# A hybrid attention layer on eight cores: at most four weight pieces in flight from the 101st on

## The chip, the cores and the metric

The kernel runs on all 8 cores of one Trainium2 chip. The metric is the device time of the slowest core in microseconds; the median of several runs counts.

## The reference

One decoder layer for 256 tokens of width 1024 in float32. Three token mixers work in parallel, and a gated sum of them is projected to the output:

```python
xn = rms_norm(x, norm_gain)
proj = xn @ w_in                       # 1024 x 11,840 columns
# y_a: gated linear attention, y_b: sparse attention with compressed blocks, y_m: memory attention
mkv = (rms_norm(mem, mem_norm_gain) @ w_mem_kv)
...
z = jnp.einsum('bscw,cwd->bscd', jnp.stack([y_a, y_b, y_m], axis=2), w_branch)
g = jax.nn.sigmoid(merge.reshape(B, S, N_BRANCH, D_MODEL))
mixed = jnp.sum(g * z, axis=2)
return x + mixed @ w_out
```

## The kernel before

Each core computes 32 of the 256 tokens and reads all the weights, some 80 MB, for them. The weights come as 148 pieces of about 512 KB (128 partitions x 1024 floats), in the fixed order of STREAM. SyncE issues one transfer for each piece into a ring of 17 slots, and waits before it only until TensorE has used the piece 17 places ahead. TensorE takes the pieces in the same order, waits for each one's landing, and does the other matmuls and transposes between them by a fixed plan. A landing is counted on the slot's own semaphore: 16 for a whole piece. The pieces from the 101st on are the last three of mgm and one of mgb (merge gates), mk1 (memory keys), za and zb (branch outputs), mv (memory values), zm and out, 48 in all.

Of the kernel before, what the change touches and what calls it, by code (L numbers as in the profile page):

```python
# [61 lines left out]
READ_XT = ("kv0", "kv1", "kv2", "gqk", "gg")  # L62

RAW_SLOTS = 17

STREAM = """
    ng*3 kv0*1 gg*1 ng*3 kv0*1 gg*1 ng*1 kv0*1 gg*2 ng*1 gg*3 kv0*1 gg*1 gqk*4 nq*2 gqk*2 nq*1 gqk*1 nq*2 gqk*1 nq*1
# [123 lines left out]
def layer(nc, io):  # L191
    ring_bank, ring_before = ring_plan()
    ctx = ExitStack()
    with ctx:
        def sb(name, shape, dt=F32):
            return ctx.enter_context(nc.sbuf_tensor(name, shape, dt))

        def sem(name):
            return ctx.enter_context(nc.semaphore(name))

        raw = sb("raw", [P, RAW_SLOTS, 2 * NCOL + max(LEAD.values())])

# [113 lines left out]
        alpha_in, sums_in, w2_in = (sem(n) for n in ("alpha_in", "sums_in", "w2_in"))  # L316
        raw_in = [sem(f"raw_in{i}") for i in range(RAW_SLOTS)]
        out_written = sem("out_written")
# [144 lines left out]
        def raw_piece(tick):  # L463
            return raw[:, tick % RAW_SLOTS, :]

        def raw_sem(tick):
            return raw_in[tick % RAW_SLOTS]

        def raw_value(tick):
            return (tick // RAW_SLOTS + 1) * 16  # L470

        block = ctx.enter_context(nc.Block())

        @block.sync
        def _(sp):
            def weights(tick):

                job, s = TICKS[tick]
                n = LEAD.get(job, 0)
                dst, arrived = raw_piece(tick)[:, 0:n + 2 * NCOL], raw_sem(tick)  # L480
                if tick >= RAW_SLOTS:
                    sp.wait_ge(piece_done.sem, piece_done.of(tick - RAW_SLOTS))
                if job.startswith("cmp"):
                    w1 = (io["w_cmp_k1"], io["w_cmp_v1"])[int(job[3])]
                    src = w1[0].rearrange("(c l) d f -> (l d) c f", l=2)[:, 4 * s:4 * s + 4, :]
                    sp.dma_start(dst.rearrange("p (c f) -> p c f", c=4), src).then_inc(arrived, 16)
                    return
                if job in ("mk0", "mk1", "mv"):
                    w, c0 = io["w_mem_kv"][0], {"mk0": 0, "mk1": NCOL, "mv": D}[job]
                elif job[0] == "z":  # L490
                    w, c0 = io["w_branch"][0, "abm".index(job[1])], 0
                elif job == "out":
                    w, c0 = io["w_out"][0], 0
                else:
                    w = io["w_in"][0]
                    c0 = {"kv0": C_NKV, "kv1": C_NKV + NCOL, "kv2": C_NKV + 2 * NCOL, "nq": C_NQ, "gqk": C_GQ,
                          "gv": C_GV, "gg": C_GG, "ng": C_NGATE, "mq": C_MQ, "mg": C_MG, "mga": C_MERGE,
                          "mgb": C_MERGE + D, "mgm": C_MERGE + 2 * D}[job]
                src = w.rearrange("(k p) n -> p k n", p=P)
                if PIECES[job] == 8:  # L500
                    sp.dma_start(dst, src[:, s, c0 - n:c0 + 2 * NCOL]).then_inc(arrived, 16)  # L501
                else:
                    sp.dma_start(dst.rearrange("p (k n) -> p k n", k=2), src[:, 2 * s:2 * s + 2, c0:c0 + NCOL]
                                 ).then_inc(arrived, 16)

            def x_load(t):
                sp.dma_start(xtok[:, t, :], io["x"][0, t * P:(t + 1) * P, :]).then_inc(x_in[t], 16)

            def rope_load():
                sp.dma_start(pos_i[:, 0:NT], io["positions"][0].rearrange("(t p) -> p t", p=P),  # L510
                             allow_slow_non_contiguous=True).then_inc(rope_in, 16)
                sp.dma_start(pos_i[:, NT:], io["own_positions"].unsqueeze(1)).then_inc(rope_in, 16)
                sp.dma_start(norm_row[:, 0:HALF], io["rope_inv"].unsqueeze(0)).then_inc(rope_in, 16)
                sp.dma_start(norm_row[:, HALF:HALF + HD], io["nsa_q_norm"][0].unsqueeze(0)).then_inc(rope_in, 16)
                sp.dma_start(norm_row[:, HALF + HD:], io["nsa_k_norm"][0].unsqueeze(0)).then_inc(rope_in, 16)

            def mask_load():
                sp.dma_start(masks[:, :], io["masks"]).then_inc(mask_in, 16)
                sp.dma_start(causal, io["causal"]).then_inc(mask_in, 16)

            def w2_load():
                for kind, name in enumerate(("w_cmp_k2", "w_cmp_v2")):
                    sp.dma_start(w2[:, kind, :, :], io[name][0].rearrange("(b f) d -> f b d", f=P)).then_inc(w2_in, 16)

            def alpha_load():
                sp.dma_start(walpha[0:RANK, :], io["w_gla_alpha"][0]).then_inc(alpha_in, 16)
                sp.dma_start(walpha[RANK:RANK + 1, :], io["b_gla_alpha"]).then_inc(alpha_in, 16)
                sp.dma_start(neg_row, io["not_past"]).then_inc(alpha_in, 16)
                sp.dma_start(pick[:, :], io["pick"]).then_inc(alpha_in, 16)

            def sums_load():
                sp.dma_start(sums[:, :, :], io["decay_sums"].rearrange("(t p) n -> p t n", p=P)).then_inc(sums_in, 16)

            def mem_load():
                sp.dma_start(memx[:, :, :], io["mem"][0].rearrange("(t p) n -> p t n", p=P)).then_inc(mem_in, 16)

            loads = {"x0": lambda: x_load(0), "x1": lambda: x_load(1), "rope": rope_load, "mask": mask_load,
                     "w2": w2_load, "alpha": alpha_load, "sums": sums_load, "mem": mem_load}

            sp.dma_start(xot[:, :, :], io["x_own"]).then_inc(xot_in, 16)  # L540
            sp.dma_start(vec[:, :], io["vectors"]).then_inc(vec_in, 16)
            for tick in range(NTICK):
                for name in [name for name in LOADS if LOADS[name] == tick]:
                    loads[name]()
                weights(tick)
            sp.wait_ge(final_done.sem, final_done.of())
            sp.dma_start(io["out"], result[:, :, :].rearrange("p c s -> p (c s)")).then_inc(out_written, 16)
            sp.wait_ge(out_written, 16)
# [1113 lines left out]
```

## Time and profile before

| | |
|---|---|
| median of 3 runs | 270.97 us (270.51 to 272.4) |
| profiled execution | 271.24 us, span of the slowest core 269.5 us |
| spans of the cores | 263.8 to 269.5 us, granted clock 0.920 to 0.949 |
| busy | PE 227.9 us (85%), PEld 134.7, DVE 63.1, ACT 59.7, POOL 22.1 |
| moved by DMA | 81.41 MB, mean 302 GB/s |
| chain that ended last | DMA 44%, PE 39%, SyncE's queue 10% of the span |
| a piece of w_out, issue to landing | 17.6 us in the median |

The busy shares are averages over the whole span. The DMA share is that of the core's 16 transfer engines, and the chain names for each stretch what released it.

### The profile page before, as it was taken

How to read it: one execution, taken by the hardware profiler on the slowest of the kernel's cores; microseconds unless marked ns; L12 is line 12 of the kernel's file. 1: busy time of each engine (PE TensorE's matmuls, PEld its weight loads, DVE VectorE, ACT ScalarE, POOL GpSimd, SP SyncE). 2: the span in 40 equal slices, each digit the busy share in tenths (PEclk: the TensorE clock that was granted, in tenths of full speed). 3: DMA queues.
4: the chain of work that ended last, by engine and by line, in shares of the span. 5: the costliest groups of instructions: out<-in, count | busy, mean ns of one | idle time of the engine just before them, and what ended most of it. 6: DMA issues, size and time to landing. Idle time of an engine off the chain costs nothing.

```text
span 269.5 us, 4435 instructions; the slowest of 8 cores (263.8 to 269.5 us)
## 1 busy us (share of the span) xinstructions
PE 227.9 (85%) x1834; PEld 134.7 (50%) x1834; DVE 63.1 (23%) x143; ACT 59.7 (22%) x145; POOL 22.1 (8%) x34
## 2 busy tenths in 40 slices
PE   1399987999998697998689999989999997937564
PEld 1174433666645343643146579667668664702121
DVE  2130030970132005020502763461010012210100
ACT  3430044830102007160323350421033022000000
POOL 3000005565000000000000600000000000000000
PEclk9999999999999799999979997999999999895775
DMA  6999999999999999999999999799999999999970
GB/s 163 293 320 316 310 321 321 313 330 319 310 296 272 312 316 319 296 333 328 340 333 321 289 300 304 231 281 333 312 322 339 325 289 348 314 297 360 348 279 33
DMA packets 29485, 81.41 MB, mean 302 GB/s; under 512 B 3632, under 2 KB 8456, under 8 KB 29465
## 3 DMA queue, kind: packets, MB, share of 16 engines
q1 hardware_dynamic: 29465, 81.13, 94.6%
q8 instruction: 15, 0.25, 0.4%
q14 instruction: 5, 0.04, 0.0%
HBM read 80.98 MB, written 0.13 MB: 301 GB/s over the span
## 4 chain that ended last, share of the span: by engine, by line
DMA 44%; PE 39%; SPq 10%; ACT 2%; DVE 2%; issue 2%; DVEq 0%; ACTq 0%
DMA raw<-in_w_in 18%; PE ps L628 11%; PE ps L598 8%; DMA memx<-in_mem 7%; DMA raw<-in_w_mem_kv 7%; DMA raw<-in_w_out 6%; PE ps L615 6%; DMA raw<-in_w_cmp_v 6%; SPq L501 5%; PE ps L621 4%; PE ps L560 3%; PE ps L702 2%; ACT share_l L935 1%; PE ps L705 1%; PE ps L611 1%
## 5 line engine op out<-in xcount | busy, mean ns | idle before, releaser
L621 PE MATMUL ps<-raw,xt 128*128 128x512 f32 x96 | 46.5, 629 | 5.7 <-DMA raw<-in_w_in 5.5
L598 PE MATMUL ps<-raw,xo 128*32 128x256 f32 x512 | 39.2, 401 | 13.1 <-DMA raw<-in_w_in 13.1
L621 PEld LDWEIGHTS ps<-raw,xt 128*128 128x128 f32 x96 | 18.3, 200 | 27.7 <-issue 27.0
L628 PE MATMUL ps<-xt,raw 128*128 128x256 f32 x128 | 29.5, 384 | 0.0
L598 PEld LDWEIGHTS ps<-raw,xo 128*32 128x32 f32 x512 | 13.4, 110 | 30.3 <-DMA raw<-in_w_in 11.7
L628 PEld LDWEIGHTS ps<-xt,raw 128*128 128x128 f32 x128 | 23.7, 190 | 5.5 <-issue 2.5
L615 PE MATMUL ps<-xt,raw 128*128 128x256 f32 x64 | 16.0, 392 | 0.0
L615 PEld LDWEIGHTS ps<-xt,raw 128*128 128x128 f32 x64 | 11.5, 189 | 2.8 <-issue 1.6
L1530 POOL TENSOR_TENSOR share_b<-share_c,vect 64x480 f32<-64x480 f32 x8 | 11.8, 1472 | 8.6 <-ACT share_c L1001 6.0
L934 ACT ACT_TABLE_LOAD x6 | 7.7, 1283 | 20.0 <-DVE share_k L1196 19.0
L598 PE MATMUL ps<-raw,share_b 128*32 128x256 f32 x128 | 9.0, 395 | 3.5 <-DMA raw<-in_w_mem_kv 3.5
L1208 DVE TENSOR_REDUCE ssk<-squares 128x4 f32<-128x256 f32 x7 | 2.9, 416 | 37.9 <-ACT vs L985 29.9
L598 PE MATMUL ps<-raw,yt_m 128*32 128x256 f32 x64 | 7.1, 573 | 3.2 <-DMA raw<-in_w_branch 2.7
L598 PE MATMUL ps<-raw,acct 128*32 128x256 f32 x64 | 6.9, 554 | 2.7 <-DMA raw<-in_w_out 2.2
L635 PE MATMUL ps<-raw,share_b 128*64 128x128 f32 x128 | 8.4, 278 | 0.5 <-DMA raw<-in_w_cmp_v 0.5
L1536 POOL TENSOR_TENSOR share_d<-qgo,gexp 128x640 f32<-128x640 f32 x1 | 1.5, 1531 | 85.5 <-ACT gexp L935 85.5
L1412 DVE COPY share_c<-ps 128x512 f32<-128x512 f32 x2 | 1.4, 692 | 30.6 <-PE ps L628 30.6
L635 PEld LDWEIGHTS ps<-raw,share_b 128*64 128x64 f32 x128 | 6.8, 136 | 3.0 <-issue 2.2
L935 ACT ACTIVATE squares<-ps 128x256 f32<-128x256 f32 x7 | 2.8, 393 | 23.4 <-PE ps L621 15.9
L1096 ACT COPY share_c<-ps 128x512 f32<-128x512 f32 x2 | 1.2, 588 | 29.5 <-PE ps L628 29.5
L598 PEld LDWEIGHTS ps<-raw,share_b 128*32 128x32 f32 x128 | 3.6, 109 | 6.7 <-DMA raw<-in_w_mem_kv 4.5
L1237 DVE TENSOR_TENSOR rdup<-rope_a,rsk 128x256 f32<-128x256 f32 (+1 forms) x7 | 5.6, 806 | 1.7 <-issue 1.5
(240 smaller groups left out, 266.0 us busy)
## 6 DMA issues: line engine op xcount, KB each, us to landing
raw<-in_w_in SPq DMA_DIRECT2D x76, 512.0 KB, 17.1
raw<-in_w_branch SPq DMA_DIRECT2D x24, 512.0 KB, 18.1
raw<-in_w_mem_kv SPq DMA_DIRECT2D x16, 512.0 KB, 17.7
raw<-in_w_in SPq DMA_DIRECT2D x8, 536.0 KB, 12.3
raw<-in_w_in SPq DMA_DIRECT2D x8, 520.0 KB, 14.0
raw<-in_w_out SPq DMA_DIRECT2D x8, 512.0 KB, 17.6
raw<-in_w_cmp_k SPq DMA_DIRECT2D x4, 512.0 KB, 13.1
raw<-in_w_cmp_v SPq DMA_DIRECT2D x4, 512.0 KB, 14.2
```

Source lines behind the costliest of these rows:

```text
L501: sp.dma_start(dst, src[:, s, c0 - n:c0 + 2 * NCOL]).then_inc(arrived, 16)
L560: ins = pe.transpose(bank[0:m, n * k:(n + 1) * k], src, ident[0:k, 0:k])
L598: ins = pe.matmul(own_bank(job)[j * TO:(j + 1) * TO, 0:OC], st, w[:, j * OC:(j + 1) * OC], start=first, stop=last, skip_group_check=True)
L615: ins = pe.matmul(o, w[:, NCOL + m * P:NCOL + (m + 1) * P], xt[:, s, :], start=first and m % 2 == 0, stop=last, skip_group_check=True)
L621: ins = pe.matmul(tall_bank(t), xt[:, 2 * s + d, t * P:(t + 1) * P], w[:, d, :], start=first and d == 0, stop=last and d == 1)
L628: ins = pe.matmul(o, w[:, d, m * P:(m + 1) * P], xt[:, 2 * s + d, :], start=first and d == 0 and m % 2 == 0, stop=last and d == 1, skip_gr ...
L635: ins = pe.matmul(own_bank(job)[u * HD:(u + 1) * HD, 0:P], blocks[:, int(job[3]), 4 * s + c, :], w[:, c, u * P:(u + 1) * P], start=first a ...
L702: pe.matmul(o, loga[:, 1, c], sums[:, 1, :], start=True, stop=False, skip_group_check=True)
L934: act.preload_act_table_set(loaded[0])
L935: return act.activation(out_, in_, func, **kw)
L1237: tt(rdup[:, n % 2, 0:c * OC].rearrange("p (g c d) -> p g c d", g=NKV, c=c), src, r, ALU.mult).then_inc(finish_done.sem, 1)
L1530: tt(dst[:, :, 0:NCMP, :], src, pe_, ALU.add).then_inc(cmp_blocks_done.sem, 1)
```

## The change

From piece 100 on (counted from 0), SyncE also waits, before it issues a piece, until the piece four places ahead has landed whole. The order of the pieces, the ring and all other work are as before.

```diff
 RAW_SLOTS = 17
+CLOSE_FROM, AHEAD = 100, 4
...
                 if tick >= RAW_SLOTS:
                     sp.wait_ge(piece_done.sem, piece_done.of(tick - RAW_SLOTS))
+
+                if tick >= CLOSE_FROM:
+                    sp.wait_ge(raw_sem(tick - AHEAD), raw_value(tick - AHEAD))
```

## Rows read from the trace of the kernel before

**Rows 1.** The chain that ended last, its end: start us, us, what.
```profile
219.93 1.82 PE ps L598 x29
221.75 19.82 DMA raw<-in_w_mem_kv
...
247.56 16.98 DMA raw<-in_w_out
264.53 0.04 issue
```

**Rows 2.** Stages of core 5: busy time and count of each engine, clock, DMA share, GB/s.
```profile
180.00:200.00 20.00, 20.00 (x162) 14.60 (x164) 2.12 (x4) 1.70 (x6) 0.00 (x0) 1.00 0.99 322
220.00:240.00 20.00, 14.71 (x178) 9.97 (x173) 4.67 (x10) 3.10 (x6) 0.00 (x0) 0.91 0.97 302
240.00:255.00 15.00, 9.41 (x82) 2.85 (x82) 1.17 (x4) 0.37 (x1) 0.00 (x0) 0.67 1.01 355
255.00:269.50 14.50, 8.28 (x68) 2.58 (x68) 0.76 (x2) 0.75 (x2) 0.00 (x0) 0.62 0.46 169
```

**Rows 3.** Timeline of SyncE's queue: start us, us, transfers issued.
```profile
170.45 0.33 SPq L501 DMA_DIRECT2D raw<-in_w_in  x1
...
235.38 13.42 SPq L501 DMA_DIRECT2D raw<-in_w_out  x8
```

## The prediction

> Where the change acts, the kernel is bound by its weight stream, with TensorE close behind. From 180 us to 255 us the transfer engines are busy for 97 to 101% of the time in these rows, at 302 to 355 GB/s [rows 2], and the chain that ended last runs through the transfer of a memory piece (19.82 us) and of an output piece (16.98 us) [rows 1]. A 512 KB piece takes 1.6 us at 330 GB/s, so a flight of about 17 us means some ten pieces in flight. That is a queue, not a latency that the end pays for.
>
> The change shortens this queue from about ten pieces to four. It removes no byte and adds a second wait on SyncE, which is no bottleneck. A piece will be issued later and should land at nearly the same time: four pieces are 6.4 us of work, three of them still cover 4.8 us while the next one is issued, and an issue takes 0.33 us alone and 13.42 us for eight, 1.7 us each with their waits [rows 3]. TensorE is full between 180 and 220 us [rows 2] with pieces landed ahead of it, so a landing that moves by a microsecond costs nothing there. The final 5.0 us behind the last landing at 264.53 us [rows 1] stay.
>
> A small gain is possible at the end. From 255 us to the last landing 169 GB/s x 14.5 us = 2.45 MB move in 9.5 us, 258 GB/s against 355 just before [rows 2]: by my estimate some engines finish about 2.6 us before the last. If four pieces keep the sixteen engines in step, and the slow ones get the bandwidth that the fast ones leave, up to that much comes back; I count 1.2 us of it. Against it: an engine that runs ahead now starves.
>
> The strongest way to the other side: every landing waits for the slowest engine, and with four pieces the gap until the next issue empties the others; 4% of the 85 us from 180 to 264.5 us would be 3.4 us, giving 274.4 us.
>
> 270.97 - 1.2 = 269.8 us, with a range of 266.4 to 273.8 us. Chances: faster by over 1% 0.28, within 1% 0.50, slower by over 1% 0.22.

## The result and the profile after

The changed kernel is slower: its runs stand at 1.0106 times those of the kernel before, with a 95% interval of 1.0066 to 1.0145. That is 2.9 us of 271 us. The medians are 275.01 us (five runs, 273.95 to 282.4) and 271.03 us (five runs, 270.51 to 279.79); two of the later and one of the earlier runs had a die at a lower clock and are left out of the ratio. The profiled execution took 275.01 us with a slowest span of 273.2 us; the forecast range ended at 273.8 us.

The end of the chain that ended last, changed kernel, core 6 (start us, us, what); it answers to [rows 1].

```profile
211.02 3.65 PE ps L632 x16
214.67 0.29 PE ps L602
214.96 5.35 DMA raw<-in_w_branch
220.31 0.02 issue
220.33 0.02 SPq L486
220.35 0.03 issue
220.38 6.66 DMA raw<-in_w_mem_kv
227.03 0.02 issue
227.05 0.02 SPq L486
...
232.67 10.23 DMA raw<-in_w_mem_kv
...
254.80 6.92 DMA raw<-in_w_out
261.73 0.02 issue
261.74 0.02 SPq L486
261.76 0.03 issue
261.79 6.53 DMA raw<-in_w_out
268.32 0.04 issue
```

Most flights in this chain now take 5.4 to 6.9 us, one 10.2 us, in place of 17 to 20 us, as four pieces in flight let one expect, but the end of one piece now releases the issue of the next (SPq L486). The last landing is at 268.32 us and was at 264.53 us; the tail behind it is 4.9 us and was 5.0 us. On these two cores, the slowest of each kernel, the whole loss lies ahead of the last landing; in the mean of all eight cores the tail grew as well, from 4.5 to 4.9 us.

The stages of the changed kernel, core 6, columns as in [rows 2]; the first row spans the beginning of the gate.

```profile
180.00:190.00 10.00, 10.00 (x81) 7.33 (x80) 1.11 (x3) 0.97 (x4) 0.00 (x0) 0.96 0.76 235
205.00:250.00 45.00, 35.91 (x338) 23.12 (x336) 5.35 (x12) 3.50 (x7) 0.00 (x0) 0.89 0.97 300
```

The same stretches of the kernel before, core 5.

```profile
180.00:190.00 10.00, 10.00 (x82) 7.20 (x80) 1.43 (x3) 1.11 (x5) 0.00 (x0) 1.00 1.00 322
205.00:250.00 45.00, 36.34 (x347) 23.41 (x346) 5.35 (x12) 3.51 (x7) 0.00 (x0) 0.89 1.00 324
```

Two things are seen. From 180 to 190 us the stream falls from 322 to 235 GB/s at a DMA share of 0.76: the queue runs down. From 205 to 250 us it stays at 300 in place of 324 GB/s, at nearly the same share. The mean of the eight cores says the same: a share of 0.90 in place of 0.99 from 180 to 190 us, and 308 in place of 327 GB/s from 205 to 250 us.

SyncE's own waits from 176 to 258 us: first core 0 of the changed kernel, then core 5 of the kernel before (engine line waited for: us in total, times, longest us).

```profile
SPq L486 <- DMA raw<-in_w_branch: 28.9, 24, 3.2
SPq L486 <- DMA raw<-in_w_mem_kv: 20.5, 13, 2.6
SPq L486 <- DMA raw<-in_w_in: 16.5, 7, 10.1
SPq L486 <- DMA raw<-in_w_out: 3.0, 3, 1.2
SPq L505 <- PE ps L602: 1.9, 7, 0.3
```

```profile
SPq L501 <- PE ps L598: 20.6, 23, 3.6
SPq L501 <- PE ps L628: 13.3, 6, 5.3
```

Before, a slot that TensorE had not yet given back held SyncE, with some ten pieces in flight. After, it is nearly always the landing of the piece four places ahead, the first time for 10.1 us.

Each piece has sixteen landings, one for each transfer engine. Read from the traces as the mean of the eight cores, in us from the start of each core's span. Pieces are counted from 0, and differences in the text are taken before rounding.

```
                       piece:     99    103    107    123    139    147
before   last of 16            185.3  191.6  197.9  224.3  251.1  262.3
         median                181.6  187.9  194.2  221.6  246.8  258.4
         last less first         6.3    5.7    5.8    5.7    9.7    9.0
changed  last of 16            184.1  190.3  198.1  225.2  252.2  264.8
         median                180.7  189.4  196.5  224.4  250.6  263.7
         last less first         5.7    1.6    2.4    2.0    2.1    2.0
```

The piece counts as landed at the last of the sixteen. Before, the first engine was 6 to 10 us, about four to six pieces, ahead of the last one, and the median engine about 3 to 4 us. The gate holds the first engine's lead to 2 or 3 us, by holding back the engines in front: the median engine ends 5.3 us later and the last one 2.6 us later. Of these 2.6 us, 1.5 us arise in the last eight pieces, which take the last engine 12.7 us in place of 11.2 us. The Trainium skill, DMA: Bandwidth & Descriptors, section "Why a DMA increments its semaphore by 16 and not by 1", says that a transfer runs on up to 16 engines that finish independently, and that only the full 16 means all has landed; the spread of 9.0 us at piece 147 agrees.

### The profile page after: what moved, and what is told of

Read it like the earlier page. It is cut to its first block, busy times and chain, and to the rows that moved or that the text cites. A ratio compares the mean times of both kernels' runs of the same rounds, so it can differ in the third digit from the quotient of the medians.

```text
span 273.2 us, 4483 instructions; the slowest of 8 cores (266.5 to 273.2 us)
## 1 busy us (share of the span) xinstructions
PE 225.5 (83%) x1834; PEld 133.9 (49%) x1834; DVE 63.0 (23%) x143; ACT 59.6 (22%) x145; POOL 22.1 (8%) x34
## 4 chain that ended last, share of the span: by engine, by line
DMA 48%; PE 35%; SPq 11%; ACT 2%; DVE 2%; issue 2%; DVEq 0%; ACTq 0%
DMA raw<-in_w_in 18%; PE ps L632 9%; DMA raw<-in_w_mem_kv 8%; DMA memx<-in_mem 7%; PE ps L602 6%; PE ps L619 6%; SPq L505 5%; DMA raw<-in_w_cmp_v 5%; DMA raw<-in_w_out 5%; DMA raw<-in_w_branch 4%; PE ps L625 4%; PE ps L564 4%; ACT share_l L939 1%; PE ps L706 1%; SPq L507 1%
## 5 line engine op out<-in xcount | busy, mean ns | idle before, releaser
L625 PE MATMUL ps<-raw,xt 128*128 128x512 f32 x96 | 44.6, 608 | 4.0 <-DMA raw<-in_w_in 3.7
L632 PE MATMUL ps<-xt,raw 128*128 128x256 f32 x128 | 30.1, 391 | 0.0
L625 PEld LDWEIGHTS ps<-raw,xt 128*128 128x128 f32 x96 | 17.7, 194 | 24.7 <-issue 24.0
L632 PEld LDWEIGHTS ps<-xt,raw 128*128 128x128 f32 x128 | 24.4, 195 | 5.6 <-issue 2.5
L619 PE MATMUL ps<-xt,raw 128*128 128x256 f32 x64 | 16.0, 392 | 0.0
L619 PEld LDWEIGHTS ps<-xt,raw 128*128 128x128 f32 x64 | 11.5, 189 | 2.8 <-issue 1.6
L602 PE MATMUL ps<-raw,acct 128*32 128x256 f32 x64 | 7.5, 551 | 4.9 <-DMA raw<-in_w_out 4.4
L602 PE MATMUL ps<-raw,yt_m 128*32 128x256 f32 x64 | 6.0, 486 | 3.9 <-DMA raw<-in_w_branch 3.4
L602 PEld LDWEIGHTS ps<-raw,acct 128*32 128x32 f32 x64 | 1.5, 128 | 10.3 <-DMA raw<-in_w_out 9.5
## 6 DMA issues: line engine op xcount, KB each, us to landing
raw<-in_w_cmp_k SPq DMA_DIRECT2D x4, 512.0 KB, 13.7
```

The costliest lines, as they stand in the source:

```text
L602: ins = pe.matmul(own_bank(job)[j * TO:(j + 1) * TO, 0:OC], st, w[:, j * OC:(j + 1) * OC], start=first, stop=last, skip_group_check=True)
L619: ins = pe.matmul(o, w[:, NCOL + m * P:NCOL + (m + 1) * P], xt[:, s, :], start=first and m % 2 == 0, stop=last, skip_group_check=True)
L625: ins = pe.matmul(tall_bank(t), xt[:, 2 * s + d, t * P:(t + 1) * P], w[:, d, :], start=first and d == 0, stop=last and d == 1)
L632: ins = pe.matmul(o, w[:, d, m * P:(m + 1) * P], xt[:, 2 * s + d, :], start=first and d == 0 and m % 2 == 0, stop=last and d == 1, skip_gr ...
```

## The experiments

Each verdict is a ratio to the kernel before on the same chip, with its 95% interval. Landings are told against the one trace of the kernel before. The variants' traces come from other chips, and at piece 90, before any gate from piece 100 on acts, their median engine is already 0.5 to 1.1 us later there (0.3 us in the changed kernel; 3.7 us in the last variant, whose chip was slower throughout).

**The gate on pieces 100 to 103 alone**

```diff
-                if tick >= CLOSE_FROM:
+                if CLOSE_FROM <= tick < CLOSE_FROM + 4:
```

> Only pieces 100 to 103 wait for the piece four places ahead; from 104 on the queue may fill again to its old depth. Theory A (each gated piece costs: engines that are done with their share stand idle until the slowest has landed its share and the next piece is issued; 44 of the 48 gated pieces are gone): within 0.5 us of the kernel before, and the spread between the first and the last of the sixteen landings of a piece grows again from about 2 us to over 6 us by the end. Theory B (the one emptying of the queue near 182 us, a slice at 94 GB/s, is the loss and the rest is even): as slow as the changed kernel, about 1.0% over before.

Measured: 1.0095 (1.0053 to 1.0136). The mean DMA share from 180 to 190 us is 0.81 (0.99 before). The median engine is 3.3 us late at piece 107 and 3.0 us late at piece 147. The spread grows again, from 2.7 us at piece 107 to 9.6 us at 147, and so the last engine ends 4.1 us late. Theory A falls as the only cause: four waits cost as much as forty-eight. Its word on the spread was right.

**One single wait, on piece 100**

```diff
-                if tick >= CLOSE_FROM:
+                if tick == CLOSE_FROM:
```

> Only piece 100 waits for piece 96; every other piece is issued as in the kernel before. Theory B1 (one stop of the issue costs: the queue, some ten pieces deep, must run down until the slowest engine has landed piece 96, and the engines that are ahead stand idle): the same 0.7 to 1.1% as with four gated pieces, with a slice well under 250 GB/s near 182 us. Theory B2 (each of the four waits has its part): about a quarter, 0.2 to 0.3%.

The first set of runs gave no interval. The second: 1.0044 (0.9984 to 1.0104), which leaves both expectations open by time alone. Its trace decides more: the median engine's landings of pieces 107 and 147 are both 3.0 us later than before, 2.0 us more than its lag at piece 90, and the last engine's landing of piece 147 is 3.0 us later. For B2 less than 1 us had been expected at piece 107. Core 6, SyncE's queue (start us, us, transfers issued), its wait, and the stages from 176 us:

```profile
174.20 0.53 SPq L507 DMA_DIRECT2D raw<-in_w_mem_kv  x1
183.43 3.50 SPq L505 DMA_DIRECT2D raw<-in_w_in  x4
```

```profile
SPq L486 <- DMA raw<-in_w_in: 8.6, 1, 8.6
```

```profile
176.00:180.00 4.00, 3.26 (x22) 2.60 (x23) 3.06 (x6) 1.57 (x4) 0.00 (x0) 1.00 0.99 275
180.00:184.00 4.00, 4.00 (x31) 2.89 (x29) 0.36 (x1) 0.00 (x0) 0.00 (x0) 1.00 0.89 281
184.00:188.00 4.00, 4.00 (x24) 3.25 (x20) 0.48 (x1) 0.98 (x4) 0.00 (x0) 1.00 0.66 189
188.00:192.00 4.00, 4.00 (x43) 2.84 (x43) 0.42 (x1) 0.00 (x0) 0.00 (x0) 1.00 0.98 279
```

One wait of 8.6 us, and the stream drops to 189 GB/s after it. Three pieces were still queued when SyncE went on at 183.43 us, but most engines had finished theirs: in this trace the number of packets under way falls from 15 at 183 us to 3 at 185.5 us and is 11 at 186 us. So on this core new data flows about 2.5 us after the issue, when the engines in front have run dry. On the eight cores of the changed kernel the first engine landed piece 100 between 3.0 and 3.4 us after its issue; less the 1.3 us that its share takes at the least, that is about 2 us by my estimate.

The slowest engine, meanwhile, went faster. From piece 96 to piece 99 its landings followed each other in 1.31 us in the mean of the cores, against 1.53 us before; the kernels with 4 and with 48 gated pieces show 1.33 and 1.35 us. On 20 of these 24 cores it was 1.21 to 1.27 us, which is what eight packets of 4,096 bytes at the median 159 ns come to. It did not last: with one wait the last landing of piece 103 is 0.1 us later than before, and that of piece 107 1.4 us. In the 12 us that begin 2 us after the landing of piece 96 such a packet took 206 to 208 ns in the mean in these three kernels, against 183 ns before.

**A gate that closes slowly: ten places from piece 70 on, four from piece 100**

```diff
-                if tick >= CLOSE_FROM:
-                    sp.wait_ge(raw_sem(tick - AHEAD), raw_value(tick - AHEAD))
+                if tick >= 70:
+                    ahead = max(AHEAD, 10 - (tick - 70) // 5)
+                    sp.wait_ge(raw_sem(tick - ahead), raw_value(tick - ahead))
```

> Gate from piece 70 with ten places ahead, closing to four places at piece 100 and staying there. Theory B1 (the abrupt stop costs): median engine's landing of piece 107 within 1 us of before, 0.3% over before at the end. Theory E (to bring the engines in step costs the same idle time whether at once or spread): median engine 2 to 3 us later at piece 107 and about 1% over before.

Measured: 1.0098 (1.0054 to 1.0142). An earlier set of runs gave 1.0036 (0.9892 to 1.0181), which tells nothing. Core 7, the stages from 180 us, and 205 to 250 us:

```profile
180.00:184.00 4.00, 4.00 (x29) 2.74 (x28) 0.48 (x1) 0.97 (x4) 0.00 (x0) 0.93 1.03 271
184.00:188.00 4.00, 4.00 (x35) 2.76 (x37) 0.43 (x1) 0.00 (x0) 0.00 (x0) 0.81 0.96 300
...
205.00:250.00 45.00, 40.22 (x342) 25.40 (x340) 5.35 (x12) 3.50 (x7) 0.00 (x0) 0.78 0.98 303
```

There is no deep drop any more: the lowest 4 us stretch of any core between 176 and 200 us has 216 GB/s, against 126 GB/s with the single wait. And yet the median engine is 3.0 us late at piece 107 (2.2 us in the changed kernel), 2.2 us more than its lag at piece 60. Theory E holds: what costs is to bring the engines in step, at once or spread, and not the shape of the stop.

**Eight places ahead in place of four**

```diff
-CLOSE_FROM, AHEAD = 100, 4
+CLOSE_FROM, AHEAD = 100, 8
```

> From piece 100 on, the wait is for the piece eight places ahead. Theory A: the first engine may run up to eight pieces ahead of the last, about 12 us, and the spread before the change was 6 to 10 us, so the wait hardly binds: within 0.4% of before. Theory B': any wait for a landing on SyncE costs its reissue: 48 waits of some 0.05 us, thus about 1% as in the changed kernel.

Measured: 0.9991 (0.9965 to 1.0017). The spread is 6.2 us at piece 107 and 6.0 us at piece 147. On the slowest core SyncE waited for landings 41 times from 176 to 258 us, 48.1 us in all. The same 48 waits on SyncE cost nothing where the front engines have room. That the wait as such costs is ruled out.

**Four places ahead from piece 17 on**

```diff
-CLOSE_FROM, AHEAD = 100, 4
+CLOSE_FROM, AHEAD = 17, 4
```

> The same wait for the piece four places ahead, but from piece 17 on: 131 gated pieces in place of 48. Theory A: the loss grows with the number of gated pieces, 2.7 times the 2.9 us of the changed kernel, thus about 8 us, 279 us; less where the stream is not the bound before 170 us. Theory B (one emptying): about 3 us as with 48 gated pieces. Theory C (only the last eight pieces lose, as the difference of the last landing grows from 1.1 us at piece 139 to 2.5 us at piece 147): about 3 us too.

Measured: 1.0194 (1.0147 to 1.0241), which is 5.3 us over 272.1 us: less than the 8 us of theory A, more than the 3 us of B and C. The last landing is 7.0 us late and the median engine 8.9 us. There was no stop near 182 us, and still the median engine lost 4.8 us up to piece 99 and 4.1 us more from there to 147, where the engines had long been in step. So a running cost is real beside the one of getting in step: 4.1 us over 48 pieces are about 0.09 us a piece, and 3.1 us over 40 pieces about 0.08 us in the changed kernel from piece 107 on. It is not even: of the 3.1 us, 1.5 us fall on the last eight pieces, and there the last engine takes 13.7 us in this kernel, against 11.2 us before. Theory C was right that these pieces lose, and wrong that they alone do.

**Four places ahead for the last eight pieces alone**

```diff
-CLOSE_FROM, AHEAD = 100, 4
+CLOSE_FROM, AHEAD = 140, 4
```

> The gate with four places ahead acts on the last eight pieces alone, those of the output weights, so the queue runs down near 240 us. Theory B1 with the giving back (engines that are ahead would be idle at the end in any case, since the first of them ends 9 us before the last): within 0.4% of before, and the last piece's sixteen landings within about 2 us in place of 9 us. Theory F (a stop costs its 3 us wherever it stands): about 1% over.

Measured: 1.0005 (0.9892 to 1.0119), too wide to tell; a second set gave no interval. In its trace the spread at piece 147 is 2.3 us, and from the last landing of piece 139 to that of 147 it takes 13.3 us. In the other kernels whose gate stands at four places up to the end it is 12.7 us (from piece 100), 13.6 us (closing slowly) and 13.7 us (from piece 17); in those without such a gate at the end 11.2 us (before), 11.3 us (one wait), 11.4 us (eight places) and 11.7 us (four waits). So the last landing does move here, by 1.5 to 2.5 us; what that makes of this kernel's time stays open.

## Why the prediction was wrong: the queue in flight is counted from the slowest engine, and half of the engines stand two pieces or more ahead of it

The main cause of the measured 1.06% (1.0066 to 1.0145) is that the gate waits for the last of sixteen transfer engines and by that holds the other fifteen within 2 or 3 us of it, where the first had run 6 to 10 us ahead and the median one about 3 to 4 us. With the wait on one piece alone, the 101st, the median engine was 3.0 us late seven pieces on (1.0 us of it already ten pieces before the wait, in a trace from another chip) and stayed so; with the same 48 waits set eight places ahead the kernel took 0.9991 times the time before (0.9965 to 1.0017). It is the narrow lead that costs, not the wait.

**What bounds the kernel.** The forecast said: the weight stream, with TensorE full from 180 to 220 us and a microsecond there without a price. Right. The last landing moved from 264.53 to 268.32 us in the profiled cores, and the tail behind it was 4.9 us after 5.0 us. That TensorE is full beyond 200 us shows in this row of the kernel before, core 5 (PE busy 19.94 of 20 us, clock 1.00, DMA share 1.02, 330 GB/s):

```profile
200.00:220.00 20.00, 19.94 (x156) 14.44 (x148) 0.03 (x1) 4.08 (x10) 0.00 (x0) 1.00 1.02 330
```

**From ten pieces in flight to four, with issue and landing at nearly the same time.** The first half is right: a flight fell from 17.6 to 6.8 us for the output pieces. The second half is where the forecast failed. It reckoned that four pieces are 6.4 us of work and that the three left cover 4.8 us while the next is issued. That is true of the slowest engine alone. The landings of one piece by the sixteen engines were 5.7 to 6.6 us apart around the 101st piece in the mean of the cores, and the median engine was 3.7 us ahead of the last. So when the slowest landed the piece that was waited for, the first engine had done all three pieces queued behind it and the median engine had under 1 us of them left; and new data came about 2 us after the issue (estimated from the first engine's landing, 3.0 to 3.4 us after it). With the wait on the 101st piece alone SyncE stood there for 8.6 us on the slowest core, and the stream fell to 189 GB/s for 4 us. Averages that were known before, a DMA share of 1.0 and a flight of 17 us, say nothing of this spread.

**The gain at the end.** The forecast put 2.6 us between the mean engine and the last one, and counted 1.2 us of it as coming back because slow engines get the bandwidth that fast ones leave. The median engine was in fact 3.9 us ahead of the last one at the last piece. The spread did close, from 9.0 to 2.0 us there, and the last engine's distance from the median from 3.9 to 1.2 us. But it closed from the front: the first engine ended 9.6 us later, and the last landing came 2.6 us later, not 1.2 us sooner. This term had the wrong sign. Two things stand behind that. The slow engine does go faster when the others are idle, but the kernel before had this already: on every core its last three pieces landed 1.25 to 1.26 us apart in the mean, against 1.60 us in the mean of the last 48. In the changed kernel, where all engines work to the end, they landed 1.58 us apart. And at the stop near 182 us, where it went faster too (1.35 us a piece over three pieces, 1.53 us before), nothing was left of it soon after: with the gate on four pieces the last landing of the fourth of them came at 191.6 us, as before, and four pieces on it was 1.2 us late.

**The sum as the runs show it**, in the mean of the eight cores. The median engine is 2.2 us late seven pieces behind the gate's beginning, and loses 3.1 us in the 40 pieces that follow, together 5.3 us; less 2.7 us since the last engine ends only 1.2 us behind the median in place of 3.9 us. That leaves 2.6 us on the last landing, against 2.9 us by the ratio. Counted from the lag that the traces show before the gate acts, getting in step cost 1.9 to 2.3 us in four kernels: with the gate on one piece, on four, on 48, and closing slowly. The two costs are separate: with the gate on four pieces alone the first remained and the giving back was lost, for 1.0095 (1.0053 to 1.0136); with the gate from the 18th piece on the second grew, for 1.0194 (1.0147 to 1.0241). The second is not even: 1.5 of the 2.6 us on the last landing arise in the last eight pieces.

**The way to the other side.** The forecast named it: the slowest engine empties the others at each landing, 3.4 us, 274.4 us. That was the mechanism, and it was given too little weight. Its size came near the 2.9 us by luck, for the 4% behind it were taken from no row, and no cost of getting in step stood in it. It is not all idle time either. From 205 to 250 us the engines' mean busy share fell by 2.1 points (0.998 to 0.977), and a packet of 4,096 bytes took 203.2 ns in place of 198.1 ns in the mean, 2.6% more, with an equal median of 159 ns. Why packets are slower when the engines go in step was not tested.

**Causes ruled out.** An abrupt stop is not needed: with a gate that closed slowly from the 71st piece on, no stretch of 4 us between 176 and 200 us fell under 216 GB/s on any core (126 GB/s with the single wait), and the loss was 1.0098 (1.0054 to 1.0142). The wait as such is not it: with eight places SyncE waited for landings 41 times, 48.1 us in all, on the slowest core, and lost nothing. TensorE's clock was lower on four cores of the changed kernel's profiled run (0.81 from 200 to 220 us on core 0), but the slowest core had 1.00 there, and even on core 0 SyncE waited only 1.9 us for TensorE's slots from 176 to 258 us, against 69 us for landings.

**Open.** A wait for half of the sixteen landings would separate the slowest engine from the short queue; such a count can be met before the piece has landed whole, and no time for it was measured. How much a gate over the last eight pieces alone costs is not settled by time (1.0005, 0.9892 to 1.0119), though in its trace these pieces take the last engine 13.3 us, against 11.2 us before.

## What to carry to other kernels

A transfer that has landed whole tells of its slowest engine; before a wait on landings limits the queue, compare the spread of a piece's landings over the engines (here 6 to 10 us) with the work that stays queued behind the awaited piece (here 4.8 us) less the time from issue to data (here about 2 us, an estimate). With eight places in place of four, seven pieces or 11 us stay queued, and nothing was lost (0.9991); with four the kernel lost once when the gate closed and then again along the way. In this kernel a deep queue lets the engines drift apart until the end, where the drift shows as a tail; but the slowest engine runs through that tail faster (1.26 us a piece in place of 1.60 us), so that taking the tail away by holding the front back gained less than it cost.

## What the runs showed of the hardware that had not been expected

- The sixteen engines of one core drift 5 to 10 us apart on equal shares of a stream of 512 KB pieces, and drift apart again within 40 pieces (from 3.1 us at piece 107 to 8.9 us at 147) when a wait has brought them together.
- While most engines idle, the slowest goes faster: with 1, 4 and 48 gated pieces its landings of pieces 97 to 99 came 1.31 to 1.35 us apart in the mean, against 1.53 us before, and the last three pieces of the kernel before came 1.25 to 1.26 us apart in the mean on every core. Eight packets of 4,096 bytes at the median 159 ns are 1.27 us. After the stop the lead was gone again by piece 103 (191.6 us with four gated pieces, as before), while packets took 206 to 208 ns in the mean in place of 183 ns.
- After an idle stretch, packets flow again about 2 us after SyncE's issue began (estimated from the first landing, 3.0 to 3.4 us after the issue on the eight cores of the changed kernel; 183.43 to 186 us on one core of the kernel with one wait), where the issue instruction itself takes 0.33 us.
